# Attention of a two-branch mixer in pairs of heads on the array's halves, with scaling moved behind the output product

## What was changed

The 16 heads are taken as 8 pairs. The two heads of a pair lie on partitions 0 to 63 and 64 to 127, so that their score products use different row halves of the array and their value products different column halves. The latent heads without their rotated part are produced already turned, by products with the weights stationary; only the 32 rotated columns are still made in rows, turned, and added to the scores by separate products of 32 rows. The values come out turned too; a product of the reciprocals with the identity spreads them, and VectorE multiplies. The norms of the two outputs are applied when the product with w_o is added to the residual, their squares are summed by GpSimd and a product with ones, and the half of w_o for the grouped branch is multiplied before the last pair's values and right after them. The input projection takes the grouped queries first. The signs of the queries are turned so that a minimum serves the softmax. The calls of `tensor_warm` in the mixer are gone.

```diff
--- before.py
+++ after.py
@@ -187,13 +187,14 @@
             memory_rows_again(2)
             memory(2, 0)
             memory(2, 1)
-        stream.append((("in", l + 1, 1), w2in[:, :, 512:1024]))
-        stream.append((("in", l + 1, 2), w2in[:, :, 1024:IN2]))
-        stream.append((("in", l + 1, 0), w2in[:, :, 0:512]))
+        for part in range(3):
+            stream.append((("in", l + 1, part), w2in[:, :, 512 * part:min(512 * (part + 1), IN2)]))
         stream.append((("q_b", l + 1), kp(a["w_q_b_2"][l], 2)))
         stream.append((("kv_b", l + 1), kp(a["w_kv_b_2"][l], 1)))
-        for half in range(2):
-            stream.append((("w_o", l + 1, half), kp(a["w_o_2"][l], KD)[:, :, half * 512:(half + 1) * 512]))
+        for branch, k0 in (("grouped", 0), ("latent", KD // 2)):
+            for half in range(2):
+                stream.append((("w_o", l + 1, branch, half),
+                               kp(a["w_o_2"][l], KD)[:, k0:k0 + KD // 2, half * 512:(half + 1) * 512]))
...
+PAIRS = HQ
+GROUPED = PAIRS // 2
+SCORE_BANKS = ((0, 1), (2, 3))
+TURN_BANKS = (4, 5)
+VALUE_BANK = (6, 6, 6, 6, 7, 6, 7, 6)
+OUT_SUM_BANK = 6
+W_O_BANKS = {("grouped", 0): (0, 1), ("grouped", 1): (2, 3), ("latent", 0): (4, 5), ("latent", 1): (0, 1)}
...
+def tensor_latent_heads(c, s):
+
+    pe, l, psum = c.pe, s.l, c.psum
+    pe.wait_ge(*c.lat_cols.of(l, 0))
+    (n,) = c.weights.of("q_b", l)
+    rows = [w.rearrange("p (h d) -> p h d", h=HQ) for _, w in tensor_load(c, n)]
+    for m in range(GROUPED):
+        for k, w in enumerate(rows):
+            for i in range(2):
+                last = mm(c, psum[side(i), Q_NOPE_BANKS[m // 2], m % 2 * T:(m % 2 + 1) * T], w[:, 2 * m + i, 0:NOPE],
+                          s.latent[:, k, :], k == 0, k == 1)
+                if m % 2 and k == 1:
+                    last.then_inc(*c.q_nope.next(l, m // 2, i))
+    tensor_turn_key_latent(c, s)
...
+    for t in range(TT):
+        for k, w in enumerate(rows):
+            last = mm(c, psum[:, Q_ROPE_BANK, t * T:(t + 1) * T].rearrange("p (h d) -> p h d", h=HQ),
+                      s.latent[:, k, t * P:(t + 1) * P], w[:, :, NOPE:], k == 0, k == 1)
+    last.then_inc(c.used, 1)
...
+    pe.wait_ge(*c.lat_cols.of(l, 1))
+    (n,) = c.weights.of("kv_b", l)
+    ((_, w),) = tensor_load(c, n)
+    w = w.rearrange("p (h d) -> p h d", h=HQ)
+    for m in range(GROUPED):
+        for i in range(2):
+            last = mm(c, psum[side(i), K_NOPE_BANKS[m // 2], m % 2 * T:(m % 2 + 1) * T], w[:, 2 * m + i, 0:NOPE],
+                      s.latent[:, 2, :])
+            if m % 2:
+                last.then_inc(*c.k_nope.next(l, m // 2, i))
+    for t in range(TT):
+        last = mm(c, psum[:, V_BANKS[t], :].rearrange("p (h d) -> p h d", h=HQ), s.latent[:, 2, t * P:(t + 1) * P],
+                  w[:, :, NOPE:])
+    last.then_inc(c.used, 1)
+
...
+def tensor_pair_scores(c, s, p):
+
+    l, banks = s.l, SCORE_BANKS[p % 2]
+    if p >= 2:
+        for i in range(2):
+            c.pe.wait_ge(*c.pair_exp.of(l, p - 2, i))
+    latent = p >= GROUPED
+    q, k = (s.qnT[:, p - GROUPED], s.knT[:, p - GROUPED]) if latent else (s.qT[:, p], s.kT[:, p // 2])
+    last = [None, None]
+    for t in range(TT):
+        for i in range(2):
+            last[i] = mm(c, c.psum[:, banks[i], t * T:(t + 1) * T], q[side(i), t * P:(t + 1) * P], k[side(i), :],
+                         not latent or t == 0, not latent)
+    if latent:
+        for t in range(TT):
+            for i in range(2):
+                h = 2 * (p - GROUPED) + i
+                four = slice(h % 4 * ROPE, (h % 4 + 1) * ROPE)
+                last[i] = mm(c, c.psum[:, banks[i], t * T:(t + 1) * T], s.qrT[four, h // 4, t * P:(t + 1) * P],
+                             s.krT[four, :], False, t == TT - 1)
+    for i in range(2):
+        last[i].then_inc(*c.pair_scored.next(l, p, i))
+
...
+def tensor_pair_turns(c, s, p):
+    l = s.l
+    for i in range(2):
+        c.pe.wait_ge(*c.pair_exp.of(l, p, i))
+        if p >= 1:
+            c.pe.wait_ge(*c.pair_kept.of(l, p - 1, i))
+        tensor_turn_weights(c, TURN_BANKS[i], lambda t: s.w[:, p % 2, i, t, :]).then_inc(*c.pair_turned.next(l, p, i))
...
+def tensor_pair_values(c, s, p):
+
+    pe, l, b = c.pe, s.l, VALUE_BANK[p]
+    for i in range(2):
+        pe.wait_ge(*c.pair_kept.of(l, p, i))
+    if bank_before(p) is not None:
+        pe.wait_ge(*c.att_in.of(l, bank_before(p)))
+    if p == GROUPED:
+        pe.wait_ge(*c.q_angles_in.of(l))
+    for j in range(TT):
+        for i in range(2):
+            mm(c, c.psum[side(i), b, 0:T], pair_value(s, p, i, j), s.wT[:, p % 2, i, j, :], j == 0, j == TT - 1)
+    pe.wait_ge(*c.pair_inverse.of(l, p))
+    last = [None, None]
+    for t in range(TT):
+        for i in range(2):
+            last[i] = mm(c, c.psum[side(i), b, T + t * P:T + (t + 1) * P],
+                         s.rec[:, 2 * p + i, t:t + 1].to_broadcast([P, 64]), c.ident)
+    for i in range(2):
+        last[i].then_inc(*c.pair_valued.next(l, p, i))
+
...
+def tensor_out_product(c, s, branch, half):
+
+    for n in c.weights.of("w_o", s.l, branch, half):
+        for k, w in tensor_load(c, n):
+            for t, b in enumerate(W_O_BANKS[branch, half]):
+                last = mm(c, c.psum[:, b, :], c.cols[:, k + (GROUPED if branch == "latent" else 0), t * P:(t + 1) * P], w,
+                          k == 0, k == GROUPED - 1)
+        last.then_inc(c.used, 1)
+
...
-    pe.wait_ge(*c.q_in.of(l))
-    tensor_warm(c, Q_BANKS[3], 9)
-    pe.wait_ge(*c.roped.of(l))
...
+    tensor_latent_heads(c, s)
+    tensor_turn_heads(c, s)
...
+    for step in range(PAIRS + 2):
+        if step < PAIRS:
+            if step == 1:
+                pe.wait_ge(*c.v_in.of(l))
+            if step == GROUPED:
+                pe.wait_ge(*c.q_angles_in.of(l))
+            tensor_pair_scores(c, s, step)
+        if 1 <= step <= PAIRS:
+            tensor_pair_turns(c, s, step - 1)
+        if step >= 2:
+            if step == PAIRS + 1:
+                tensor_out_product(c, s, "grouped", 0)
+            tensor_pair_values(c, s, step - 2)
+        if step == GROUPED - 1:
+            tensor_turn_query_angles(c, s)
+
+    tensor_out_product(c, s, "grouped", 1)
+    pe.wait_ge(*c.att_in.of(l, PAIRS - 1))
+    for br in range(2):
+        pe.wait_ge(*c.out_squares.of(l, br))
...
+            o = br * TT + t
+            last = mm(c, c.psum[:, OUT_SUM_BANK, o:o + 1], s.squares[:, br, t * P:(t + 1) * P], c.ones[:, 0:1])
+    last.then_inc(*c.out_summed.next(l))
+    pe.wait_ge(*c.out_cols.of(l, PAIRS - 1))
+    tensor_out_product(c, s, "latent", 0)
+    pe.wait_ge(*c.out_added.of(l))
+    tensor_out_product(c, s, "latent", 1)
...
+def vector_lowest(c, s, p, i):
+
+    vec, l = c.vec, s.l
+    vec.wait_ge(*c.pair_scored.of(l, p, i))
+    if p >= 2:
+        vec.wait_ge(*c.pair_exp.of(l, p - 2, i))
+    bank = c.psum[:, SCORE_BANKS[p % 2][i], :].rearrange("p (t k) -> p t k", t=TT)
+    vec.tensor_reduce(s.low[:, p % 2, i, :], bank, AX.X, ALU.min).then_inc(*c.pair_low.next(l, p, i))
+
...
+def vector_pair_kept(c, s, p, i):
+    vec, l = c.vec, s.l
+    vec.wait_ge(*c.pair_turned.of(l, p, i))
+    if p >= 2:
+        vec.wait_ge(*c.pair_valued.of(l, p - 2, i))
+    vec.tensor_copy(s.wT[:, p % 2, i], c.psum[:, TURN_BANKS[i], :].rearrange("p (j n) -> p j n", j=TT)
+                    ).then_inc(*c.pair_kept.next(l, p, i))
+
...
+def vector_pair_inverse(c, s, p):
+    c.vec.wait_ge(*c.pair_exp.of(s.l, p, 1))
+    c.vec.reciprocal(s.rec[:, 2 * p:2 * p + 2, :], s.tot[:, 2 * p:2 * p + 2, :]).then_inc(*c.pair_inverse.next(s.l, p))
+
...
+def vector_pair_attended(c, s, p):
+    vec, l, b = c.vec, s.l, VALUE_BANK[p]
+    for i in range(2):
+        vec.wait_ge(*c.pair_valued.of(l, p, i))
+    if p >= 2:
+        vec.wait_ge(*c.out_cols.of(l, p - 2))
+        vec.wait_ge(*c.att_squared.of(l, p - 2))
+    vec.tensor_copy(s.att[:, p % 2, :], c.psum[:, b, 0:T]).then_inc(*c.v_own.next())
+    vec.wait_ge(*c.v_own.all())
+    vec.tensor_tensor(s.att[:, p % 2, :], s.att[:, p % 2, :], c.psum[:, b, T:2 * T], ALU.mult).then_inc(*c.att_in.next(l, p))
+
+
+def vector_add_scaled(c, s, branch, half):
+
+    br = int(branch == "latent")
+    c.vec.wait_ge(*product_done(c, "w_o", s.l, branch, half))
+    cs = slice(half * 512, (half + 1) * 512)
+    for t in range(TT):
+        last = c.vec.scalar_tensor_tensor(out=c.x[:, t, cs], in0=c.psum[:, W_O_BANKS[branch, half][t], :],
+                                          scalar=s.hs[:, 2, t, br:br + 1], in1=c.x[:, t, cs], op0=ALU.mult, op1=ALU.add)
+        if (branch, half) == ("latent", 1):
+            last.then_inc(*c.x_added.next("w_o", s.l, t))
+    if (branch, half) == ("grouped", 0):
+        last.then_inc(*c.out_added.next(s.l))
+    elif (branch, half) != ("latent", 1):
+        last.then_inc(*c.v_own.next())
+
...
+    vec.wait_ge(*c.qk_turned.of(l, "k", 0))
```

(215 more changed lines are left out.)

435 lines of the change are left out of this document (154 added, 281 removed).

## The computation

```python
def parallel_mixer(h, w_in, gqa_q_norm, gqa_k_norm, mla_q_norm, mla_kv_norm, w_q_b, w_kv_b,
                   out_norm_gqa, out_norm_mla, w_o, cos_g, sin_g, cos_m, sin_m):
    B, S, _ = h.shape
    proj = h @ w_in                                    # 1024 -> 1184
    q_g, k_g, v_g, q_lat, kv_lat = jnp.split(proj, IN_OFFSETS, axis=-1)
    q_g = apply_rope(rms_norm(q_g.reshape(B, S, 8, 64), gqa_q_norm), cos_g, sin_g)
    k_g = apply_rope(rms_norm(k_g.reshape(B, S, 2, 64), gqa_k_norm), cos_g, sin_g)
    v_g = v_g.reshape(B, S, 2, 64)
    o_g = blocked_attention(q_g.reshape(B, S, 2, 4, 64), k_g, v_g, 64 ** -0.5)
    c_q = rms_norm(q_lat, mla_q_norm)                  # width 256
    q_m = (c_q @ w_q_b).reshape(B, S, 8, 96)
    q_m = jnp.concatenate([q_m[..., :64], apply_rope(q_m[..., 64:], cos_m, sin_m)], axis=-1)
    c_kv = rms_norm(kv_lat[..., :128], mla_kv_norm)
    k_rope = apply_rope(kv_lat[..., 128:].reshape(B, S, 1, 32), cos_m, sin_m)
    kv = (c_kv @ w_kv_b).reshape(B, S, 8, 128)
    k_m = jnp.concatenate([kv[..., :64], jnp.broadcast_to(k_rope, (B, S, 8, 32))], axis=-1)
    o_m = blocked_attention(q_m[:, :, :, None, :], k_m, kv[..., 64:], 96 ** -0.5)
    merged = jnp.concatenate([rms_norm(o_g, out_norm_gqa), rms_norm(o_m, out_norm_mla)], axis=-1)
    return merged @ w_o

def layer(x):
    x = x + parallel_mixer(rms_norm(x, ln_mix), ...)
    x = x + memory_cross_attention(rms_norm(x, ln_mem), ...)
    return x + expert_choice_moe(rms_norm(x, ln_ffn), ...)   # 16 experts, 32 tokens each
```

## Baseline

| | before |
|---|---|
| median of 3 runs | 1532.99 us (1531.77 to 1538.65) |
| profiled execution, its time | 1535.93 us |
| its span | 1534.6 us |
| PE busy | 1317.0 us (86%) |
| PE weight load busy | 737.5 us (48%) |
| DVE / ACT / POOL busy | 399.7 / 217.1 / 40.3 us |
| DMA | 462.64 MB, mean 301 GB/s |
| mean granted clock of TensorE | 0.922 of full |

### Profiler output for the unedited kernel

The page is one execution under the profiler, slowest core; times in us unless marked ns, Lnnn a source line. Parts: engine busy times, 40 slices in busy tenths (PEclk is TensorE's granted clock), DMA queues, the critical chain, the costliest instruction groups (busy, mean ns, idle before and its releaser), DMA issues.

```text
span 1534.6 us, 16051 instructions
## 1 busy us (share of the span) xinstructions
PE 1317.0 (86%) x6668; PEld 737.5 (48%) x6668; DVE 399.7 (26%) x1037; ACT 217.1 (14%) x483; POOL 40.3 (3%) x89
## 2 busy tenths in 40 slices
PE   6999899999999999899899896666698998866654
PEld 5885644544545444455766542211356755522121
DVE  1781311111121211314542321000235513310002
ACT  3030201001010010212321300000123202100001
POOL 0000000000000000001100000000002001000000
PEclk9999899999999999999799997887897999987687
DMA  8943499999999999984003379999980032899995
GB/s 280 396 185 110 165 387 421 421 421 421 421 422 421 421 421 421 389 310 165 0 29 137 120 304 421 421 421 422 398 321 17 3 135 91 334 421 422 421 422 205
DMA packets 89351, 462.64 MB, mean 301 GB/s; under 512 B 13578, under 2 KB 15804, under 8 KB 39612
## 3 DMA queue, kind: packets, MB, share of 16 engines
q1 hardware_dynamic: 88988, 460.52, 74.9%
q10 hardware_dynamic: 288, 1.05, 0.2%
HBM read 460.49 MB, written 1.05 MB: 301 GB/s over the span
## 4 chain that ended last, share of the span: by engine, by line
PE 39%; issue 32%; DMA 19%; DVE 5%; ACT 3%; SPq 2%; POOL 0%; ACTq 0%; POOLq 0%; DVEq 0%
PE psum L610 35%; DMA weight_ring<-w_gate 7%; DMA weight_ring<-w_down 5%; DMA moe_spare_slot<-w_down 4%; DMA weight_ring<-w_up 3%; PE psum L1753 2%; SPq L546 1%; ACT columns L740 1%; PE psum L690 1%; DVE squares L1991 0%; DVE columns L748 0%; PE psum L1871 0%; ACTq L1597 0%; DVE r_affinityT L2380 0%; DVE residual L1427 0%
## 5 line engine op out<-in xcount | busy, mean ns | idle before, releaser
L610 PE MATMUL psum<-weight_ring,moe_slots 128*32 128x512 f32 (+1 forms) x1728 | 314.8, 657 | 54.9 <-DMA weight_ring<-w_gate 29.4
L610 PEld LDWEIGHTS psum<-weight_ring,moe_slots 128*32 128x32 f32 (+1 forms) x1728 | 92.5, 132 | 241.9 <-issue 236.8
L610 PE MATMUL psum<-weight_ring,moe_hiddenT 128*64 128x512 f32 (+1 forms) x768 | 163.4, 702 | 46.8 <-DMA weight_ring<-w_down 38.9
L610 PE MATMUL psum<-weight_ring,columns 128*128 128x512 f32 (+3 forms) x464 | 167.8, 522 | 6.2 <-ACT columns L740 2.8
L610 PE MATMUL psum<-columns,weight_ring 128*128 128x256 f32 x576 | 127.8, 383 | 7.3 <-ACT columns L740 7.3
L610 PEld LDWEIGHTS psum<-weight_ring,columns 128*128 128x128 f32 x464 | 85.6, 193 | 84.3 <-issue 70.4
L610 PEld LDWEIGHTS psum<-columns,weight_ring 128*128 128x128 f32 x576 | 110.2, 192 | 23.4 <-ACT columns L740 8.3
L610 PEld LDWEIGHTS psum<-weight_ring,moe_hiddenT 128*64 128x64 f32 (+1 forms) x768 | 53.3, 138 | 135.6 <-issue 135.4
L1440 ACT ACTIVATE moe_out_high<-psum,moe_slot_weight 128x512 fp32r<-128x512 f32 x48 | 30.3, 683 | 564.0 <-PE psum L610 564.0
L1397 DVE SCALAR_TENSOR_TENSOR moe_out_low<-psum,moe_slot_weight,moe_out_high 128x512 fp32r<-128x512 f32 x48 | 33.8, 747 | 253.6 <-ACT moe_out_high L1440 253.6
L610 PE MATMUL psum<-moe_pick,normed_rows 128*128 128x128 f32 x768 | 95.1, 284 | 4.6 <-DVE moe_pick L1373 4.6
(11 more groups left out here) (277 smaller groups left out, 1362.1 us busy)
## 6 DMA issues: line engine op xcount, KB each, us to landing
weight_ring<-w SPq DMA_DIRECT2D x156, 1024.0 KB, 19.6
weight_ring<-w_up SPq DMA_DIRECT2D x59, 1024.0 KB, 19.3
weight_ring<-w_gate SPq DMA_DIRECT2D x53, 1024.0 KB, 26.1
weight_ring<-w_down SPq DMA_DIRECT2D x44, 1024.0 KB, 26.6
weight_ring<-w_in SPq DMA_DIRECT2D x18, 1024.0 KB, 12.8
columns<-w SPq DMA_DIRECT2D x9, 1024.0 KB, 17.7
squares<-w SPq DMA_DIRECT2D x9, 1024.0 KB, 19.8
memory_keys_values<-w SPq DMA_DIRECT2D x9, 1024.0 KB, 19.3
```

What stands on the lines that cost most here:

```text
L610: return c.pe.matmul(o, lhsT, rhs, start=start, stop=stop)
```

## Forecast, written ahead of the run

TensorE, mostly serial, was taken to bound the mixers and the DMA engines the expert stages. Earlier start 6, loop 8 and work behind it 8 made 22 us a layer, 44 for two: 1533 - 44 = 1489 us, range 1470 to 1512.

## On the chip

Change in run time: -4.3%.

The changed kernel takes 1471.77 us (median of 4 runs, 1461.79 to 1472.94) against 1535.82 us for the kernel before (4 runs, 1531.77 to 1538.65). The ratio is 0.9571, 95% interval 0.952 to 0.9621: about 66 us of the 1533 are gone, where 44 were forecast. Both kernels vary by some 10 us from run to run; the profiled span is 1471.6 us, 63.0 us shorter than that of before. Much of this variation lies ahead of the change: in the profiled executions of this case the first mixer starts at 667.7 to 678.2 us, though no edit touches a stage ahead of it.

The account below looks back on a forecast made before the run.

Parts of the forecast that it names:

- What is saved in a mixer reaches the end nearly whole.: Both layers: a mixer ending earlier lets the next loads start earlier by as much, so its saving reaches the end nearly whole.
- The attention loop starts 6 us earlier.: Start of the attention loop: with grouped queries projected first, it moves from 729.17 to about 723, 6 us less.
- Values and scores lose 13 us to the overlap, 40% of 33.: Attention loop: values and scores of 16 heads take 33 us; overlap on array halves takes only 40% off, 13 us.
- The turning of the latent heads leaves the loop, 6 us.: Attention loop: the turning of latent heads, four times 1.08 plus 0.41, leaves it, 6 us.
- Rotated part, reciprocals and changes of the array's shape add 11 us.: Attention loop, added: rotated-part products about 5 us, spreading of reciprocals about 4, changes between array shapes about 2.
- The clock.: First eight score instructions: 3.75 us where four later took 1.03, read as a lower clock after idling.
- The loop is 8 us shorter, and VectorE comes close to TensorE.: Attention loop, 54.4 us before: net 8 us less, with VectorE then close to TensorE.
- Norms behind the product and the grouped half over the last pair, 8 us less.: Behind the loop: 9 us of norms, turning and copies leave the path, 8 us less.
- The danger that was named: Attention loop at half clock throughout: its 46 us become about 80, time about 1540 us; slower by over 0.5% had 0.04.

## Review

### Why the prediction was wrong: right way, two thirds of the size

The main cause of the gain, and its largest single part, is that two heads now compute at once on the two halves of TensorE's array: that makes scores and values 13.7 us a layer cheaper, where a layer lost 32.0 us in all. With the score products of both heads put on one row half the kernel took 1499.9 us instead of 1471.8, in part through a lower clock, and with the value and reciprocal products on one column half 1491.1 us. Per layer the lost overlap is 10.2 and 10.3 us by the steps of the groups (1.07 to 1.92 us for eight score instructions, 0.92 to 1.78 for eight of the values, 0.54 to 0.97 for eight of the reciprocals), 41 us in two layers; some 14 of them pay for products that the change itself adds. What made the gain larger than forecast is mainly TensorE's clock, 6.2 us a layer that the forecast put at nothing.

Step by step:

- *What is saved in a mixer reaches the end nearly whole.* Right. The mixers shrank by 32.0 and 31.8 us, the span by 63.0.
- *The attention loop starts 6 us earlier.* Right, 5.4 us (53.6 to 48.3 us behind the mixer's start). That the new order of the input projection does this is read from the trace; no run takes it back alone.
- *Values and scores lose 13 us to the overlap, 40% of 33.* Nearly right, with two errors that partly cancel. The 33 us add up the lengths of rows that overlap; by the steps from row to row values take 0.89 us a head (772.20 to 773.09 in the kernel before) and scores 0.87 to 1.06, some 30 us in all. And the argument was that a float32 product, two instructions in a row, keeps the halves apart part of the time. It does not: the records start in twos, and scores and values are 13.7 us cheaper (eight pairs at 0.85 and 0.86 us saved), nearly half. Putting both products of a head in a row changed nothing (1470.6 us). The Trainium skill, "TensorE: Matmul & The Clock Gate", Part 3: Packing small matmuls, says that products in different row or column groups of the array run concurrently; the trace agrees, with eight instructions in 1.07 instead of 1.92 us. The same section says that matmuls stay in strict program order; in this case's trace they start in twos even when the program has the two halves one behind the other, and the measurement decides.
- *The turning of the latent heads leaves the loop, 6 us.* Right for what leaves: 6.3 us, from 747.93 to 754.22 in the kernel before. But the turning of the rotated columns of the queries came into the loop with a wait behind it, 1.7 us (737.96 to 739.70 in the changed kernel), and the forecast did not list it.
- *Rotated part, reciprocals and changes of the array's shape add 11 us.* Somewhat too much. The rotated part adds four steps of 1.07 us and the reciprocals eight of 0.54, 8.6 us together, with the changes of shape inside these steps; with the 1.7 us above it is 10.3. The Trainium skill, "TensorEngine Tiling (Array Packing)", Key Properties, says that a change of tiling mode drains the engine; whatever that costs here lies within these steps, and TensorE was busy for 39.7 of 42 us of the loop.
- *The clock.* This step failed. The low clock was seen in the row of the first scores (3.75 us for eight instructions), but was only used as the way to a loss, and not as a cost of the kernel before that the change might end. It was 0.50 of full for 16 us of each loop before, and full in both mixers after. With more idle products around the first scores and nothing else changed, the kernel before kept the full clock and became 11 us faster (ratio 0.9927, 0.989 to 0.9965), 6 us a layer.
- *The loop is 8 us shorter, and VectorE comes close to TensorE.* Wrong: 18.7 us, and VectorE was busy for 27.2 of 42 us, TensorE for 39.7. Overlap 13.7, turning 6.3 and clock 6.2, less 8.6 and 1.7 added, make 15.9; the last 2.8 us are not told apart.
- *Norms behind the product and the grouped half over the last pair, 8 us less.* Right by the trace: 7.9 us. No run takes this part back alone either.

The sum was 22 us a layer and should have been 32. Of the 10 us missing, 6.2 are the clock, 2.8 are open, and the rest is small errors both ways. The likeliest time of 1489 us missed 1471.8 by 17 us. That median still lies at the lower edge of the range of 1470 to 1512; the ratio measured side by side, 0.9571 of 1533 us, is 1467 us and lies below it.

The danger that was named, half clock through the whole loop for lack of idle products and with half the array in use, did not come: the clock was full through both loops. Its time was also added up wrongly: with 34 us more in each of two loops, 1489 becomes 1557 us, not 1540. Low clock did come in part in the kernel that makes the scores of both heads on one row half, with its rotated products on one quarter of the rows at a time (a mean of 0.66 over 24 us).

### What to carry to other kernels

Where products have 64 or fewer rows or columns, put two independent ones on different halves of the array: eight float32 instructions took 1.07 us where one half alone needed 1.92, and alternating them by hand was not needed (1470.6 us without, 1471.8 with). When a change takes out the gap behind which TensorE fell to half clock, count the slow stretch as a likely gain: read the clock of that stretch in the kernel before, and what it costs, from the same instruction at either level (here 3.75 and 1.96 us for eight score instructions). It stays a chance and no more, as one gap of 3.10 us went with half clock in one layer and not in the other. And look at the single records before reading an experiment: an edit that was meant to take the overlap away left it whole.

### What was not expected of the hardware

- The two halves do not follow the order of the program among each other. With four instructions of one half ahead of four of the other, they still started in twos, 13 ns apart, 0.21 us from one two to the next behind the first.
- The clock fell while TensorE was busy without a gap: with the scores of both heads on one row half it had a mean of 0.66 from 733 to 757 us, beginning with the products on one quarter of the rows. That run shows when it fell, and no run separates the quarter from what else was in flight.
- With the turned keys held back in the changed kernel, the same idle stretch of 3.10 us at the same place of the program went with half clock in one layer (6 us at 0.50) and with full clock in the other.
